# Branch projections of a four-mixer layer: whole-precision products against three passes of rounded parts and rests

## The chip, the core and the metric

The kernel runs on one core of one Trainium2 chip. The metric is the device time of one execution in microseconds (us). Before the change it is 1837.55 us, the median of 3 runs (1827.86 to 1841.9).

## What is computed

Two layers of a hybrid network over 384 tokens of 1024 channels (128 context tokens and 256 latent tokens, which share all weights). In each layer four mixers A to D (a long convolution, windowed attention, retention, latent attention) give y_a to y_d, of 256, 256, 512 and 256 channels. Each is projected to 1024 channels, gated, and the sum goes through an output projection. The change is in the projections of this part:

```python
gates = sigmoid(gate_cols.reshape(B, L, N_BRANCH, D))
merged = (gates[:, :, 0] * (y_a @ w_br_a) + gates[:, :, 1] * (y_b @ w_br_b)
          + gates[:, :, 2] * (y_c @ w_br_c) + gates[:, :, 3] * (y_d @ w_br_d))
x = layer_norm(ALPHA * x + g1 * (merged @ w_out))
```

## The kernel before

All work on a layer is cut into stages, listed once by `stages()`. Every engine walks this same list in order and does its own part of each stage, so an engine's queue is the order of the list, and an instruction that waits holds back everything behind it on its engine. Stages hand on to each other by semaphores: a PSUM bank is `filled` by TensorE (PE) and `drained` by the reader, and the eight banks are given out in turn, one to each product.

Channels come in eight blocks d = 0 to 7 of 128. The stage `br<d>` (PE, line 1353) makes the four branch products of block d: 2, 2, 4 and 2 matmuls of 128x128 weights by 128x384 activations, in F32, each into a bank of its own. VectorE (DVE) then merges: it multiplies each product by its gate (line 2592) and adds it to the block's sum (line 2595). A gate is a projection of the layer's input, in its own stage `gate<d><b>` (b = 0 to 3 for the branch): 8 x 3 matmuls (lines 977 to 979), taken through a sigmoid by ScalarE (ACT, line 1738). The gates of blocks 0 to 3 are made earlier, between the mixers. At the end of the mixers the list reads: `gate33`, `ycT` (the turn of y_c), `br0`, `br1`, `br2`, `br3`, `gate40` to `gate43`, `br4`, `gate50` to `gate53`, `br5`, and so on to `br7`, then `g1` and `out`.

Gates already use three passes. A unit of weights (128x1024) lies in a slot of `ring`. ACT copies it, rounded, to `u_hi` (`high_of_unit`, line 1830), DVE writes the rest, weight less rounded part, over the unit in its slot (`low_of_unit`, line 2289, `ring_lo` is the same memory as `ring`), and PE adds three products: rounded by rounded, rounded part by rest of the activations, rest by rounded. At which stage ACT and DVE split a unit is in the table `SPLIT_AT`: a unit is split at the first stage at which the unit two before it, whose `u_hi` place it takes, and the unit four before it, whose slot it takes, have been read. By it g40 (the weights of `gate40`) is split at the head of `br2`, g41 at `br3`, g50 at `gate43`, g51 at `br4`, g60 at `gate53`, g70 at `gate63`.

The mixers' units use four slots of `ring` in turn. The queue of SyncE (SP, line 923) issues a unit's load when the unit four before it has been read. The branch weights of block d are two units, `br<d>a` and `br<d>b`, of 128x640 each, and both count as read when the last product of `br<d>` is done. In order: g33, br0a, br0b, br1a, br1b, br2a, br2b, br3a, br3b, g40, g41, g42, g43, br4a, br4b, g50, g51. So g40 is loaded when `br2` is done, and g50 when `gate42` is done.

```python
            for name, us, js in stages():
                for u in SPLIT_AT.get(name, []):
                    high_of_unit(u)
```

These lines head the list on ACT, and the same with `low_of_unit` heads it on DVE. After `br7` the stage `g1` makes rows on PE (line 1081); ACT rounds the merged blocks to `x_hi` (line 2034), DVE writes their rests (line 2273), and `out` (lines 1368 to 1370) begins when ACT has drained the banks of `g1` (line 1813).

The outputs of the attention mixers (`oB0` to `oB2`, `oD0` to `oD2`) are copied from PSUM by DVE (line 2540), the four parts of y_c in `ycT` by ACT (line 2017).

Of the kernel before, what the change touches and what calls it, by code (L numbers as in the profile page):

```python
# [69 lines left out]
OUT_HELD = 4  # L70
BANKS = 8
# [147 lines left out]
SPLIT_AT = split_stages()  # L219
JOB_AT = {j: i for i, j in enumerate(JOBS)}  # L220
# [269 lines left out]
def build(nc, x_in, cond, units_ada, units_in, units_br, units_out, units_moe, params, hy_w3, ln_rows, router_w,  # L490
# [3 lines left out]
    with ExitStack() as ctx:  # L494
# [30 lines left out]
        rq = sb("rq", [P, 2, TOK])  # L525
        rv = sb("rv", [P, NT, 512])
        rg = sb("rg", [P, NT, 512])
        rqd = sb("rqd", [P, 2, 2, LS])
        kd = sb("kd", [P, 2, HEADS, 64])
        st_out = sb("st_out", [64, 2, HEADS * DV])  # L530
        qB = sb("qB", [P, 2, TOK])
        kB = sb("kB", [P, TOK])
        vB = sb("vB", [P, NT, P])
        rt_tmp = sb("rt_tmp", [P, 3, LS])
        yaT = sb("yaT", [P, 2, TOK])
# [10 lines left out]


# [138 lines left out]
        ycT = rv[:, :, :].rearrange("p a b -> p (a b)")[:, 0:4 * TOK].rearrange("p (a b) -> p a b", a=4)  # L686
# [29 lines left out]
        def nth(l, s, k):  # L716

            return l * per_layer[s.name] + k
# [67 lines left out]
        o_ready = sem("o_ready", 4)  # L786
# [18 lines left out]
        yb_ready, yd_ready = sem("yb_ready", 3), sem("yd_ready", 3)  # L805
# [146 lines left out]
        def _(pe):  # L952
# [178 lines left out]
            for name, us, js in stages():  # L1131
# [203 lines left out]
                elif name.startswith("br"):  # L1335
                    d = int(name[2])
                    if d == 0:
                        pe.wait_ge(ya_ready, nth(l, ya_ready, 1))
                        pe.wait_ge(yb_ready, nth(l, yb_ready, 3))
                        pe.wait_ge(o_ready, nth(l, o_ready, 4))  # L1340
                        pe.wait_ge(yd_ready, nth(l, yd_ready, 3))
                    pe.wait_ge(slot_loaded[slot_of(f"br{d}a")], loading(l, f"br{d}a"))
                    pe.wait_ge(slot_loaded[slot_of(f"br{d}b")], loading(l, f"br{d}b"))
                    wa, wb = ring[:, slot_of(f"br{d}a"), :, :], ring[:, slot_of(f"br{d}b"), :, :]
                    src = [yaT[:, 0, :], yaT[:, 1, :], ybT[:, 0, :], ybT[:, 1, :],
                           ycT[:, 0, :], ycT[:, 1, :], ycT[:, 2, :], ycT[:, 3, :], ydT[:, 0, :], ydT[:, 1, :]]
                    at = 0
                    for b, n in enumerate((2, 2, 4, 2)):
                        pe.wait_ge(drained[bank(f"br{d}{b}")], draining(l, f"br{d}{b}"))
                        o = psum[:, bank(f"br{d}{b}"), :]  # L1350
# [1534 lines left out]
```

## Time and profile before

| | us |
|---|---|
| median of 3 runs | 1837.55 |
| lowest, highest | 1827.86, 1841.9 |
| the profiled execution | 1837.38 |
| its span, first to last instruction | 1835.7 |
| TensorE matmul busy in the span | 1552.4 (85%) |
| VectorE busy | 901.6 (49%) |
| ScalarE busy | 720.1 (39%) |

The 1.7 us between the span and its execution lie around the program. All stretches below are in us from the span's start. The two layers run the same program; the rows are of the first, and the second repeats them some 901 us later.

### The profile page before, as it was taken

How to read it: one execution, taken by the hardware profiler on the slowest of the kernel's cores; microseconds unless marked ns; L12 is line 12 of the kernel's file. 1: busy time of each engine (PE TensorE's matmuls, PEld its weight loads, DVE VectorE, ACT ScalarE, POOL GpSimd, SP SyncE). 2: the span in 40 equal slices, each digit the busy share in tenths (PEclk: the TensorE clock that was granted, in tenths of full speed). 3: DMA queues.
4: the chain of work that ended last, by engine and by line, in shares of the span. 5: the costliest groups of instructions: out<-in, count | busy, mean ns of one | idle time of the engine just before them, and what ended most of it. 6: DMA issues, size and time to landing. Idle time of an engine off the chain costs nothing.

```text
span 1835.7 us, 29410 instructions
## 1 busy us (share of the span) xinstructions
PE 1552.4 (85%) x9368; PEld 1283.0 (70%) x9368; DVE 901.6 (49%) x1591; ACT 720.1 (39%) x1215; POOL 188.0 (10%) x224
## 2 busy tenths in 40 slices
PE   2899997989997589889769999898899957988884
PEld 1878896776886477667548888777768846766673
DVE  1654544333446543565737446334243465455756
ACT  2342425341233533455333533344312354344643
POOL 0001100000000352201000100000000004430010
PEclk9799897999999699999859999888999977999997
DMA  9322243442342236877172221434333503568740
GB/s 356 112 92 69 69 142 111 159 149 91 112 153 80 103 122 230 304 287 251 58 283 93 70 81 59 158 127 151 110 112 121 181 13 144 177 214 329 282 164 34
DMA packets 74442, 273.34 MB, mean 149 GB/s; under 512 B 9292, under 2 KB 9580, under 8 KB 72624
## 3 DMA queue, kind: packets, MB, share of 16 engines
q1 hardware_dynamic: 66384, 239.44, 37.7%
q0 software_dynamic: 7904, 31.98, 4.6%
q8 instruction: 80, 1.31, 0.3%
q14 instruction: 74, 0.61, 0.1%
HBM read 254.97 MB, written 17.76 MB: 149 GB/s over the span
## 4 chain that ended last, share of the span: by engine, by line
PE 57%; DVE 17%; DMA 9%; ACT 6%; issue 4%; DVEq 4%; ACTq 1%; SPq 1%; POOL 0%; POOLq 0%
PE psum L977 6%; PE psum L978 5%; PE psum L979 5%; PE psum L1353 4%; DMA ring<-units_ada 4%; DMA ring<-units_in 4%; PE psum L1533 3%; DVE ring_lo L2198 3%; PE psum L1474 2%; PE psum L1476 2%; PE psum L1475 2%; DVE ring_lo L2289 2%; PE psum L1512 2%; ACT w_hi L1747 2%; PE psum L1513 1%
## 5 line engine op out<-in xcount | busy, mean ns | idle before, releaser
L2289 DVE TENSOR_TENSOR ring_lo<-ring,u_hi 128x1024 fp32r<-128x1024 f32 x116 | 143.4, 1236 | 331.1 <-ACTq L1831 325.9
L977 PE MATMUL psum<-x_hi,u_hi 128*128 128x384 f32 x736 | 264.4, 359 | 23.0 <-DVEq L2291 14.1
L978 PE MATMUL psum<-x_lo,u_hi 128*128 128x384 f32 x736 | 254.5, 346 | 0.0
L979 PE MATMUL psum<-x_hi,ring_lo 128*128 128x384 f32 x736 | 254.2, 345 | 0.0
L1830 ACT ACTIVATE u_hi<-ring 128x1024 fp32r<-128x1024 f32 x116 | 122.7, 1058 | 269.6 <-DMA ring<-units_in 191.5
L977 PEld LDWEIGHTS psum<-x_hi,u_hi 128*128 128x128 f32 x736 | 145.1, 197 | 39.3 <-issue 16.0
L978 PEld LDWEIGHTS psum<-x_lo,u_hi 128*128 128x128 f32 x736 | 145.2, 197 | 1.6 <-issue 0.5
L979 PEld LDWEIGHTS psum<-x_hi,ring_lo 128*128 128x128 f32 x736 | 144.5, 196 | 0.0
L2198 DVE TENSOR_TENSOR ring_lo<-ring,w_hi 128x1024 fp32r<-128x1024 f32 x96 | 118.3, 1232 | 39.8 <-ACTq L1748 31.6
L1056 PE MATMUL psum<-ring,condS 128*32 128x128 f32 x1536 | 68.2, 319 | 60.9 <-DMA ring<-units_ada 60.9
L1747 ACT ACTIVATE w_hi<-ring 128x1024 fp32r<-128x1024 f32 x96 | 101.7, 1059 | 42.6 <-PE psum L1514 24.9
L1056 PEld LDWEIGHTS psum<-ring,condS 128*32 128x32 f32 x1536 | 46.2, 124 | 81.4 <-issue 80.7
L1512 PE MATMUL psum<-w_hi,hidT_hi 128*128 128x512 f32 x144 | 68.0, 472 | 40.7 <-DVEq L2200 31.9
L996 PE MATMUL psum<-u_hi,x_hi 128*128 128x256 f32 x288 | 84.9, 295 | 9.5 <-DVEq L2291 9.5
L1738 ACT ACTIVATE GR<-psum 128x384 f32<-128x384 f32 x64 | 31.4, 490 | 149.8 <-PE psum L979 147.8
L1474 PE MATMUL psum<-w_hi,xg_hi 128*128 128x512 f32 x192 | 79.3, 413 | 5.4 <-DVEq L2200 3.4
L997 PE MATMUL psum<-ring_lo,x_hi 128*128 128x256 f32 x288 | 82.8, 288 | 0.0
L998 PE MATMUL psum<-u_hi,x_lo 128*128 128x256 f32 x288 | 82.8, 287 | 0.0
L1533 PE MATMUL psum<-hot,rows_hi 128*128 128x256 f32 (+6 forms) x336 | 61.8, 294 | 21.6 <-DVEq L2724 12.3
L1476 PE MATMUL psum<-w_hi,xg_lo 128*128 128x512 f32 x192 | 77.5, 403 | 0.0
L1512 PEld LDWEIGHTS psum<-w_hi,hidT_hi 128*128 128x128 f32 x144 | 32.1, 223 | 55.5 <-issue 39.2
L1533 PEld LDWEIGHTS psum<-hot,rows_hi 128*128 128x128 f32 x336 | 49.5, 200 | 25.0 <-issue 12.8
(411 smaller groups left out, 3212.6 us busy)
## 6 DMA issues: line engine op xcount, KB each, us to landing
ring<-units_moe SPq DMA_DIRECT2D x132, 512.0 KB, 5.3
ring<-units_in SPq DMA_DIRECT2D x116, 512.0 KB, 3.5
ring<-units_ada SPq DMA_DIRECT2D x96, 512.0 KB, 4.6
R<-units_moe SPq DMA_DIRECT2D x60, 512.0 KB, 6.6
ring<-units_br SPq DMA_DIRECT2D x32, 320.0 KB, 2.9
ring<-units_out SPq DMA_DIRECT2D x16, 512.0 KB, 3.5
expert_out_rows<-RE POOLq DMA_DIRECT2D x12, 512.0 KB, 6.8
x_of_layer<-X POOLq DMA_DIRECT2D x2, 1536.0 KB, 10.7
```

Source lines behind the costliest of these rows:

```text
L977: mm(o, hi[:, c], x_hi[:, k, :], start=k == 0, stop=False)
L978: mm(o, hi[:, c], x_lo[:, k, :], start=False, stop=False)
L979: i = mm(o, lo[:, c], x_hi[:, k, :], start=False, stop=k == DT - 1)
L1056: i = mm(o[r, n * P:(n + 1) * P], condS[:, k, :], w[:, k, :], start=k < GROUPS, stop=k >= DT - GROUPS, skip_group_check=True)
L1474: mm(o, x_h, hi[:, w], start=first, stop=False, skip_group_check=True)
L1476: i = mm(o, x_l, hi[:, w], start=False, stop=last, skip_group_check=True)
L1512: mm(o, hidT_hi[:, n, f, :], hi[:, c], start=f == 0, stop=False, skip_group_check=True)
L1533: i = mm(o, a[:, t, k * P:(k + 1) * P], hot[c][:, t, 0:CHUNK_W[c]], start=n == 0, stop=n == len(steps) - 1)
L1747: F(w_hi[:, m % HI_SLOTS, :], slot(s), ACT.Copy)
L1830: F(u_hi[:, n % 2, :], ring[:, slot_of(u), :, :].rearrange("p a b -> p (a b)"), ACT.Copy)
L2198: V.tensor_tensor(rest(s), slot(s), w_hi[:, m % HI_SLOTS, :].bitcast(F32), ALU.subtract)
L2289: V.tensor_tensor(ring_lo[:, slot_of(u), :], ring[:, slot_of(u), :, :].rearrange("p a b -> p (a b)"), u_hi[:, n % 2, :].bitcast(F32), ALU. ...
```

## The change

The branch products become three passes like the gates'. Mixer outputs are written as a rounded part (ACT) and a rest (DVE). The attention outputs and y_c are taken from PSUM twice, first by ACT, then by DVE, which now drains the bank; y_a is split in one piece, its rounded part at the head of ACT's stage `qD`, its rest at DVE's stage `vD`. Each unit of branch weights is split in two, rounded part to `br_hi` (four places), rest over the unit in `ring`. The table `BRANCH_SPLIT_AT` says where: block 0 at `ycT`, 1 at `br0`, 2 at `br1`, 3 at `br2`, and block d from 4 on at `gate<d>3`. In each of these stages the branch split stands behind the unit split of `SPLIT_AT`. PE waits for `br_lo_ready` and, in block 0, for each mixer's rest where it first needs it.

```diff
+BRANCH_SPLIT_AT = {"ycT": 0, **{(f"br{d - 1}" if d < 4 else f"gate{d}3"): d for d in range(1, DT)}}
...
                     d = int(name[2])
-                    if d == 0:
-                        pe.wait_ge(ya_ready, nth(l, ya_ready, 1))
-                        pe.wait_ge(yb_ready, nth(l, yb_ready, 3))
-                        pe.wait_ge(o_ready, nth(l, o_ready, 4))
-                        pe.wait_ge(yd_ready, nth(l, yd_ready, 3))
-                    pe.wait_ge(slot_loaded[slot_of(f"br{d}a")], loading(l, f"br{d}a"))
-                    pe.wait_ge(slot_loaded[slot_of(f"br{d}b")], loading(l, f"br{d}b"))
...
                     at = 0
-                    for b, n in enumerate((2, 2, 4, 2)):
+                    for b, (n, hi, lo, ready, count) in enumerate((
+                            (2, ya_hi, ya_lo, ya_lo_ready, 1), (2, yb_hi, yb_lo, yb_lo_ready, NT),
+                            (4, yc_hi, yc_lo, yc_lo_ready, 4), (2, yd_hi, yd_lo, yd_lo_ready, NT))):
+                        if d == 0:
+                            pe.wait_ge(ready, nth(l, ready, count))
                         pe.wait_ge(drained[bank(f"br{d}{b}")], draining(l, f"br{d}{b}"))
...
                         for k in range(n):
-                            w = (wa if at < 5 else wb)[:, at % 5, :]
-                            i = mm(o[:, 0:TOK], w, src[at], start=k == 0, stop=k == n - 1)
+                            m = 2 * d + at // 5
+                            pe.wait_ge(br_lo_ready, nth(l, br_lo_ready, m + 1))
+                            c = slice(at % 5 * P, (at % 5 + 1) * P)
+                            w_h, w_l = br_hi[:, m % BR_HELD, c], ring_lo[:, slot_of(f"br{d}{'ab'[at // 5]}"), c]
+                            mm(o, w_h, hi[:, k, :], start=k == 0, stop=False)
+                            mm(o, w_h, lo[:, k, :], start=False, stop=False)
+                            i = mm(o, w_l, hi[:, k, :], start=False, stop=k == n - 1)
...
+            def high_of_branch(d):
+
+                if d == 0:
+                    act.wait_ge(outs_stored, nth(l, outs_stored, 6 * 16))
+                    act.wait_ge(filled[bank("rsb")], filling(l, "rsb"))
+                if d >= 2:
+                    act.wait_ge(filled[bank(f"br{d - 2}3")], filling(l, f"br{d - 2}3"))
+                for x in range(2):
+                    u = f"br{d}" + "ab"[x]
+                    act.wait_ge(slot_loaded[slot_of(u)], loading(l, u))
+                    F(br_hi[:, (2 * d + x) % BR_HELD, :],
+                      ring[:, slot_of(u), :, :].rearrange("p a b -> p (a b)")[:, 0:5 * P], ACT.Copy)
+                    act.drain().then_inc(br_hi_ready, 1)
+
             for name, us, js in stages():
                 for u in SPLIT_AT.get(name, []):
                     high_of_unit(u)
+                if name in BRANCH_SPLIT_AT:
+                    high_of_branch(BRANCH_SPLIT_AT[name])
...
+                elif name[:2] in ("oB", "oD"):
...
+                    F(out[:, :, k * P:(k + 1) * P], psum[:, bank(name), 0:256].rearrange("p (a b) -> p a b", a=2), ACT.Copy)
+                    act.drain().then_inc(ready, 1)
...
+            def low_of_branch(d):
+
+                for x in range(2):
+                    m, s = 2 * d + x, slot_of(f"br{d}" + "ab"[x])
+                    dve.wait_ge(br_hi_ready, nth(l, br_hi_ready, m + 1))
+                    V.tensor_tensor(ring_lo[:, s, 0:5 * P], ring[:, s, :, :].rearrange("p a b -> p (a b)")[:, 0:5 * P],
+                                    br_hi[:, m % BR_HELD, :].bitcast(F32), ALU.subtract)
+                    dve.drain().then_inc(br_lo_ready, 1)
+
             for name, us, js in stages():
                 if name != "hy":
                     for u in SPLIT_AT.get(name, []):
                         low_of_unit(u)
+                if name in BRANCH_SPLIT_AT:
+                    low_of_branch(BRANCH_SPLIT_AT[name])
...
+                elif name == "ycT":
+                    for k in range(4):
+                        dve.wait_ge(yc_hi_ready, nth(l, yc_hi_ready, k + 1))
+                        V.tensor_tensor(yc_lo[:, k, :], psum[:, bank(js[k]), 0:TOK], yc_hi[:, k, :].bitcast(F32),
+                                        ALU.subtract).then_inc(drained[bank(js[k])], 1)
+                        dve.drain().then_inc(yc_lo_ready, 1)
```

VectorE at the stage `br2`, before the change. The first row is the rest of g40, the others are the start of the merge of block 2 (R holds the merged sums, GR the gates).

```order
L2289 TENSOR_TENSOR ring_lo<-ring,u_hi 128x1024 [waits u_hi_ready]
L2587 REGISTER_ALU
L2591 REGISTER_ALU [waits gate_ready]
L2592 TENSOR_TENSOR R<-psum,GR 128x384 [waits bank_filled3]
L2591 REGISTER_ALU
L2592 TENSOR_TENSOR RE<-psum,GR 128x384 [waits bank_filled4]
```

The same place after the change.

```order
L2333 TENSOR_TENSOR ring_lo<-ring,u_hi 128x1024 [waits u_hi_ready]
L2342 TENSOR_TENSOR ring_lo<-ring,br_hi 128x640 [waits br_hi_ready] x2
L2655 REGISTER_ALU
L2659 REGISTER_ALU [waits gate_ready]
L2660 TENSOR_TENSOR R<-psum,GR 128x384 [waits bank_filled3]
L2659 REGISTER_ALU
L2660 TENSOR_TENSOR RE<-psum,GR 128x384 [waits bank_filled4]
```

The two rests of br3 now stand between the rest of g40 and the merge of block 2.

ScalarE from the last sigmoid of block 4's gates, before the change: rounded part of g50, sigmoid of `gate43`, rounded part of g51.

```order
L1738 ACTIVATE GR<-psum 128x384 [waits bank_filled5,merged_ready]
L1827 REGISTER_ALU
L1830 ACTIVATE u_hi<-ring 128x1024 [waits bank_filled5,slot_loaded0]
L1738 ACTIVATE GR<-psum 128x384 [waits bank_filled6,merged_ready]
L1830 ACTIVATE u_hi<-ring 128x1024 [waits bank_filled6,slot_loaded1]
```

The same place after the change.

```order
L1755 ACTIVATE GR<-psum 128x384 [waits bank_filled5,merged_ready]
L1844 REGISTER_ALU
L1847 ACTIVATE u_hi<-ring 128x1024 [waits bank_filled5,slot_loaded0]
L1861 REGISTER_ALU
L1864 REGISTER_ALU [waits bank_filled6]
L1865 ACTIVATE br_hi<-ring 128x640 [waits slot_loaded2]
L1865 ACTIVATE br_hi<-ring 128x640 [waits slot_loaded3]
L1755 ACTIVATE GR<-psum 128x384 [waits bank_filled6,merged_ready]
L1847 ACTIVATE u_hi<-ring 128x1024 [waits bank_filled6,slot_loaded1]
```

The two rounded parts of br4 stand behind that of g50 and ahead of the sigmoid of `gate43`.

## Rows read from the trace of the kernel before

**Rows 1.** Chain that ended last, 415 to 560: start us, us, what

```profile
444.56 3.78 DMA ring<-units_in
448.36 1.06 ACT u_hi L1830
449.47 1.22 DVE ring_lo L2289
450.97 0.56 DVE R L2592
...
454.59 0.56 DVE R L2595
...
548.81 0.56 DVE R L2595
```

**Rows 2.** PE in order of time: start us, us, instruction, [idle before <-releaser]

```profile
423.21 2.92 PE L1353 MATMUL psum<-yaT,ring 128*128 128x384 f32 x4 [2.39 <-ACTq L2018]
...
431.33 1.45 PE L1353 MATMUL psum<-yaT,ring 128*128 128x384 f32 x4
...
437.78 1.45 PE L1353 MATMUL psum<-yaT,ring 128*128 128x384 f32 x4
...
451.58 0.45 PE L977 MATMUL psum<-x_hi,u_hi 128*128 128x384 f32 x1 [0.74 <-DVE R L2592]
...
453.28 0.33 PE L977 MATMUL psum<-x_hi,u_hi 128*128 128x384 f32 x1
...
453.80 0.33 PE L977 MATMUL psum<-x_hi,u_hi 128*128 128x384 f32 x1
...
456.73 0.44 PE L977 MATMUL psum<-x_hi,u_hi 128*128 128x384 f32 x1 [0.69 <-DVEq L2291]
...
462.51 0.45 PE L977 MATMUL psum<-x_hi,u_hi 128*128 128x384 f32 x1 [1.34 <-DVEq L2291]
...
470.94 1.45 PE L1353 MATMUL psum<-yaT,ring 128*128 128x384 f32 x4
...
551.54 0.50 PE L1368 MATMUL psum<-u_hi,x_hi 128*128 128x512 f32 x1 [1.14 <-DVEq L2274]
```

**Rows 3.** ACT in order of time, `ycT` and `gate43`

```profile
420.15 0.49 ACT L2017 ACTIVATE rv<-psum 128x384 f32<-128x384 f32 x1
420.81 0.49 ACT L2017 ACTIVATE rv<-psum 128x384 f32<-128x384 f32 x1 [0.17 <-issue]
...
470.55 1.06 ACT L1830 ACTIVATE u_hi<-ring 128x1024 fp32r<-128x1024 f32 x1 [3.02 <-DMA ring<-units_in]
```

**Rows 4.** SP's queue in order of time, from `gate42` on

```profile
467.10 11.46 SPq L923 DMA_DIRECT2D ring<-units_in  x4
```

**Rows 5.** The page, part 6: out<-in, count, KB each, median us to landing

```profile
ring<-units_br SPq DMA_DIRECT2D x32, 320.0 KB, 2.9
```

**Rows 6.** Instructions of the tile x_hi: duration ns min/median/max, first and last start

```profile
L2034 ACT ACTIVATE x_hi<-R x16: 522/523/526, 542.3 to 1450.7; 128x384 fp32r<-128x384 f32 x16
```

**Rows 7.** Instructions of the tile m_lo, columns as above

```profile
L2273 DVE TENSOR_TENSOR m_lo<-R,x_hi x16: 557/558/560, 543.6 to 1471.8; 128x384 fp32r<-128x384 f32 x16
```

**Rows 8.** A stretch: us, busy by engine (PE first), PEclk the granted clock, DMA share, GB/s

```profile
423.00:426.40 3.40, 3.19 (x5) 1.85 (x6) 0.23 (x1) 0.00 (x0) 0.00 (x0) 0.50 0.02 5
```

**Rows 9.** Another stretch, PE alone: us, busy, PEclk, DMA share, GB/s

```profile
631.80:638.00 6.20, 6.18 (x29) 0.50 0.99 384
```

**Rows 10.** PE in order of time, a restart in the expert stage

```profile
631.82 1.01 PE L1533 MATMUL psum<-hot,rows_hi 128*128 128x256 f32 x3 [6.18 <-DVEq L2724]
```

**Rows 11.** PE in order of time, `gate13`, behind the scores of `sB2`

```profile
316.82 0.44 PE L977 MATMUL psum<-x_hi,u_hi 128*128 128x384 f32 x1 [2.58 <-ACT RE L1967]
```

**Rows 12.** ACT in order of time, the split of g32 behind `oD1`

```profile
396.23 1.06 ACT L1830 ACTIVATE u_hi<-ring 128x1024 fp32r<-128x1024 f32 x1 [2.37 <-DMA ring<-units_in]
```

**Rows 13.** DVE in order of time, `oB1` and `oD1`

```profile
310.77 0.42 DVE L2540 COPY ybT<-psum 128x256 f32<-128x256 f32 x1 [3.28 <-PE psum L1122]
...
397.06 0.42 DVE L2540 COPY ydT<-psum 128x256 f32<-128x256 f32 x1 [2.53 <-PE psum L1122]
```

More of the change, by code:

```diff
@@ L70 @@
 OUT_HELD = 4
+BR_HELD = 4
 BANKS = 8
@@ L525, in build @@
         rq = sb("rq", [P, 2, TOK])
+        rv_at = nc.sbuf_base
         rv = sb("rv", [P, NT, 512])
         rg = sb("rg", [P, NT, 512])
+        br_hi_at = nc.sbuf_base
         rqd = sb("rqd", [P, 2, 2, LS])
@@ L530, in build @@
         st_out = sb("st_out", [64, 2, HEADS * DV])
+        assert nc.sbuf_base - br_hi_at >= 4 * BR_HELD * 5 * P
+        qB_at = nc.sbuf_base
         qB = sb("qB", [P, 2, TOK])
@@ L1998, in _ @@
                     act.drain().then_inc(dT_ready, 1)
-                elif name == "qD":
-                    for h in range(HEADS):
-                        act.wait_ge(filled[bank(js[h])], filling(l, js[h]))
-                        F(qD[0:QK, h, :], psum[:, bank(js[h]), :][0:QK, 0:TOK], ACT.Copy).then_inc(drained[bank(js[h])], 1)
-                        act.drain().then_inc(qD_ready, 1)
                 elif name == "kD":
@@ L2013, in _ @@
                         act.drain().then_inc(vD_ready, 1)
+                elif name[:2] in ("oB", "oD"):
+                    k = int(name[2])
+                    out, ready = (yb_hi, yb_hi_ready) if name[1] == "B" else (yd_hi, yd_hi_ready)
+                    act.wait_ge(filled[bank(name)], filling(l, name))
+                    if name == "oB0":
+                        act.wait_ge(filled[bank("kr")], filling(l, "kr"))
+                    F(out[:, :, k * P:(k + 1) * P], psum[:, bank(name), 0:256].rearrange("p (a b) -> p a b", a=2), ACT.Copy)
+                    act.drain().then_inc(ready, 1)
+                elif name == "qD":
+                    act.wait_ge(ya_ready, nth(l, ya_ready, 1))
+                    F(ya_hi[:], yaT[:], ACT.Copy)
+                    act.drain().then_inc(ya_hi_ready, 1)
+                    for h in range(HEADS):
+                        act.wait_ge(filled[bank(js[h])], filling(l, js[h]))
+                        F(qD[0:QK, h, :], psum[:, bank(js[h]), :][0:QK, 0:TOK], ACT.Copy).then_inc(drained[bank(js[h])], 1)
+                        act.drain().then_inc(qD_ready, 1)
                 elif name == "ycT":
@@ L2016, in _ @@
                         act.wait_ge(filled[bank(js[k])], filling(l, js[k]))
-                        F(ycT[:, k, :], psum[:, bank(js[k]), :][:, 0:TOK], ACT.Copy).then_inc(drained[bank(js[k])], 1)
-                        act.drain().then_inc(o_ready, 1)
+                        F(yc_hi[:, k, :], psum[:, bank(js[k]), 0:TOK], ACT.Copy)
+                        act.drain().then_inc(yc_hi_ready, 1)
                 elif name == "out":
@@ L2537, in _ @@
                     t = int(name[2])
-                    out, ready = (ybT, yb_ready) if name[1] == "B" else (ydT, yd_ready)
-                    dve.wait_ge(filled[bank(name)], filling(l, name))
-                    V.tensor_copy(out[:, :, t * P:(t + 1) * P], psum[:, bank(name), 0:256].rearrange("p (a b) -> p a b", a=2)).then_inc(drained[bank(name)], 1)
+                    hi, lo, high, ready = ((yb_hi, yb_lo, yb_hi_ready, yb_lo_ready) if name[1] == "B"
+                                           else (yd_hi, yd_lo, yd_hi_ready, yd_lo_ready))
+                    c = slice(t * P, (t + 1) * P)
+                    dve.wait_ge(high, nth(l, high, t + 1))
+                    V.tensor_tensor(lo[:, :, c], psum[:, bank(name), 0:256].rearrange("p (a b) -> p a b", a=2),
+                                    hi[:, :, c].bitcast(F32), ALU.subtract).then_inc(drained[bank(name)], 1)
                     dve.drain().then_inc(ready, 1)
```

25 lines of the change are left out of this document (18 added, 7 removed).

## The prediction

> **What bounds the kernel now.** I read the engines' busy times first: PE matmuls fill 85% of the span. Then the chain that ended last, in the stretch from `ycT` to `out`: it should show whether the branch products are on the path, and they are, back to back from 423.21. Where it leaves PE, it goes through the load of g40 (444.56, 3.78 us), ACT's rounding (1.06), DVE's rest (1.22) and DVE's merge of block 2 [rows 1]. So in this stretch PE sets the pace, and behind `br2` a load with two splits runs close beside it. Third, PE in order of time, for rates and for idle time [rows 2]. Two blocks start 6.45 us apart (431.33, 437.78): one block is 10 F32 products of 0.645 us. A gate's product of three passes takes 0.52 us (453.28 to 453.80, same 128x384 shape). And PE is idle in few places: 2.39 us ahead of `br0`, then 0.74, 0.69 and 1.34 us ahead of `gate40`, `gate41` and `gate42`, which wait for DVE. Gates run without idle time from there to `br4` at 470.94.
>
> **The products.** Ten products of three passes at 0.52 us are 5.20 us a block in place of 6.45, 1.25 less for each of 8 blocks in each of 2 layers. That is the gain, if the splits are ready when PE wants them.
>
> A rule of the Trainium skill (page "FP8 and Floating Point Precision", section "TensorE Precision Notes") says that a true F32 product is four passes through the array. By it a block of three would take 0.75 x 6.45 = 4.84 us, 0.36 less than the gates' row gives, and the sum below would end 5 us lower (seven blocks, two layers), near 1860. The gates' row is the same shape and form as the new passes, so the row decides.
>
> **The splits.** A branch unit has 640 columns. ACT copies 384 in 0.52 [rows 6] and 1024 in 1.06 [rows 1], so 640 in 0.74; DVE's rest takes 0.56 [rows 7] and 1.22 [rows 1], so 0.82. Between dependent neighbours ACT loses 0.17 [rows 3]; for DVE I take 0.2, an estimate from the 0.28 us between 449.47+1.22 and 450.97 [rows 1]. What matters is not this work (16 units: 12 us on ACT, 13 on DVE a layer) but where it is queued.
>
> **Block 0.** ACT starts `ycT` at 420.15 [rows 3]. It now makes br0a and br0b first (to 421.8), then y_c's four parts in steps of 0.66, the last to 424.4. DVE follows: rests of br0 to 422.8, rests of y_c to 425.8. PE starts y_a and y_b at about 421.9, 1.3 us earlier than before (423.21), stops after four products, and takes up y_c at 425.9. Six products remain, 3.1 us, so block 0 ends at 429.0 at the full clock, against 431.33. Before, the idle time of 2.39 us brought the granted clock to 0.50 for 423.0 to 426.4 [rows 8], the lower of two levels, 1.2 instead of 2.4 GHz, which costs 1.7 us. After, idle times of about 1.0 and 1.9 us surround the first products; with the same loss the end is 430.7. Gain 0.6 to 2.3, I take 1.4.
>
> **Blocks 1 to 3.** Block 1's units lie ready. Block 2's are loaded when `br0` is done: 0.3 to the issue, 2.9 to land [rows 5], 0.74, 0.2 and 0.82 make 5.0 us, just inside the 5.2 us of `br1`. Block 3's split is the trap. On ACT and on DVE it stands behind that of g40, and g40's slot comes free only when `br2` has been read. So with `br2` done at T (444.23 before, 437.78 + 6.45): load issued T+0.33, landed and rounded T+5.2, rest of g40 done T+6.5 (449.47 + 1.22 = 450.69) [rows 1], rest of br3a at T+7.5, PE at T+7.6. Before, `br3` started at T. Nothing else stands ahead of `br3` in PE's queue that could run: 7.6 us of idle PE. Behind br3's rests on DVE waits the merge of block 2 (4.2 us, 450.97 to 454.59 + 0.56 [rows 1]); it runs beside `br3`, and g41 and g42 are split in time, so the three waits of 0.74, 0.69 and 1.34 us go: 2.77 saved. What is late in their place is `br3` itself. After an idle time of 6.18 us PE ran 6.2 us at 0.50 clock [rows 9, 10]; half of that, 3.1 us, is lost. Together, up to the end of `gate43`: -1.4 - 3 x 1.25 + 7.6 - 2.77 + 3.1 = +2.8 us a layer. Without any clock loss in it and with 2.3 for block 0 it would be -1.2; with all of `br3` at half clock (5.2) and 0.6 for block 0, +5.7.
>
> **Blocks 4 to 6.** The split of block d stands at `gate<d>3`, behind g50 (g60, g70). Its load is issued when `gate42` is done, 467.10 [rows 4]; ACT rounds from 470.55 to 471.61 [rows 3], DVE's rest then runs to 472.9, that of br4a from 473.1 to 473.9. PE could start `br4` at 474.0; before, it started at 470.94. So 3.06 us idle for 1.25 us gained: +1.8, three times, +5.4 a layer. Idle times of 2.39 and 2.58 us [rows 2, 11] are in the trace, and after the first the clock stood at 0.50 for 3.4 us (loss 1.7) [rows 8]; 3.06 us is longer. I take 1.5 for each, 4.5 a layer, between 0 and 5.1.
>
> **Block 7.** At `gate73` no other unit is split, so `br7` is ready in time and 1.25 us shorter. But `out` starts (551.54) behind DVE's last addition (548.81) and the roundings and drains after it [rows 1, 2]; DVE had its own queue ahead of that merge, and the chain names DVE, not PE. So nothing is gained, PE's idle time ahead of `out` grows from 1.14 to 2.4 us, and the clock may fall: 0 to 1.7, I take 1.0.
>
> **Mixer outputs.** ACT now waits at each attention output, then DVE subtracts. At `oB1` DVE's copy of 0.42 us [rows 13] becomes a copy and a subtraction in series, about 0.5 more ahead of the scores that `gate13` waits for [rows 11]. At `oD1` the split of g32 (396.23 [rows 12]) falls behind a product that is ready at 397.06 [rows 13], 1.4 us later; DVE's maxima stand behind it, but two gates cover that. The rests of y_a (0.96) stand beside matmuls. 0.3 a layer, bounds 0 and 2.0.
>
> **Sum.** 2.8 + 5.4 + 4.5 + 1.0 + 0.3 = 14.0 us a layer, 28 in all. On the profiled execution's 1837.4 us (0.2 under the median) that is 1865. Low ends: -1.2 + 5.4 = 4.2 a layer, 1846. High ends: 5.7 + 5.4 + 5.1 + 1.7 + 2.0 = 19.9 a layer, 1877.
>
> **The rivals.**
> First, the clock holds: the idle times are there, but TensorE stays at the higher level. For it: idle times of 0.69 to 1.34 us left the next matmuls at full rate. Against it: 2.39 us did not [rows 2, 8]. Time 1846, up 0.5%.
> Second, faster: the splits are hidden, as for the gates. The mechanism would be that g40 and g50 land and are split before PE reaches `br3` and `br4`, so that no branch rest waits; it decides if their chain is shorter than one block (5.2 us) and one gate (4.2). Then only products count: 2.3 + 3.75 + 2.77 + 3.75 = 12.6 a layer at most, 1812; with block 0 at 0.6 and the three waits kept, 1821. Against it: the chains measure 7.6 and 7.2 us (467.10 - 0.3 to 474.0), and the load cannot start earlier, since its slot is still being read.
> Third, ACT's new waits at the six attention outputs hold up splits and exponentials behind them: 6 x 1.4 = 8.4 a layer in place of 0.3, 1881. For it: ACT's queue is strict and PE waits for ACT at `gate13`. Against it: ACT is idle ahead of most of what follows (2.37 us ahead of g32).
>
> **How the numbers follow.** Forecast 0.72, clock holds 0.15, faster 0.05, third rival 0.08. 1% is 18 us, about what a measurement of this kernel can tell from no change: over 1% slower is above 1856. The forecast gives that in 9 cases of 10, the third rival always, the first hardly: 0.65 + 0.08 + 0.01 = 0.74. Faster takes 0.04, the rest 0.22. The range 1846 to 1877 holds the first rival's time and the forecast's bounds.
>
> **What would show it.** In the profile after: a block of branch products 5.2 us long at clock 1.00; PE idle some 7 us ahead of `br3` and 3 us ahead of `br4`, `br5` and `br6`, released by DVE's branch rest; none ahead of `br7`; clock 0.50 behind these idle times; no wait ahead of `gate41` and `gate42`; `out` starting as long after the sigmoid of `gate73` as before. I am wrong if PE runs from `br2` into `br3` without a break, if passes take much more or less than 0.173 us, or if most of the added time lies in the attention stages.

## The result and the profile after

The changed kernel takes 1871.44 us, the median of 4 runs (1867.81 to 1872.47), against 1839.18 us for the kernel before in the runs beside it. The ratio is 1.0172, with a 95% interval from 1.0136 to 1.0207: slower by 1.4 to 2.1%. The profiled execution took 1867.81 us, its span 1866.3 us. TensorE's matmuls are busy for 1545.8 us, 6.6 us less than before, and yet the span is 30.6 us longer. So the time was not added as work on TensorE but as waiting, and behind the waits some matmuls ran at the lower clock.

The chain that ended last, in the changed kernel (start in us, duration, what), around `br3`, around `br4` and ahead of `out`:

```profile
443.59 0.19 PE psum L1370
443.94 3.50 DMA ring<-units_in
447.46 1.06 ACT u_hi L1847
448.57 1.22 DVE ring_lo L2333
449.92 0.82 DVE ring_lo L2342
450.82 0.69 PE psum L1368
...
470.31 3.48 DMA ring<-units_in
473.82 1.06 ACT u_hi L1847
474.93 1.23 DVE ring_lo L2333
476.35 0.83 DVE ring_lo L2342
477.25 0.45 PE psum L1368
...
561.53 0.56 DVE R L2663
562.20 1.23 DVE ring_lo L2309
563.62 0.56 DVE m_lo L2317
564.26 0.50 PE psum L1385
```

Before, the chain ran from the load of g40 through ACT and DVE into the merge of block 2 [rows 1], while TensorE worked on `br3`. Now it leaves TensorE at the end of `br2`, goes through the load of g40 (443.94), its rounding, its rest (L2333, the rest of a unit) and then the rest of br3a (L2342, the rest of branch weights), and only there comes back to TensorE. The same four links stand ahead of `br4` at 470.31 to 477.25, with g50 in front.

TensorE in order of time, the rows of the changed kernel that answer to [rows 2]: the first row of some blocks (start, duration, engine, line, operation, tiles, shape; in brackets the idle time ahead and its releaser):

```profile
425.79 0.44 PE L1368 MATMUL psum<-ya_hi,br_hi 128*128 128x384 f32 x1 [1.23 <-DVEq L2344]
429.81 0.44 PE L1368 MATMUL psum<-yc_hi,br_hi 128*128 128x384 f32 x1 [1.65 <-DVEq L2645]
...
433.08 0.34 PE L1368 MATMUL psum<-ya_hi,br_hi 128*128 128x384 f32 x1
...
438.35 0.33 PE L1368 MATMUL psum<-ya_hi,br_hi 128*128 128x384 f32 x1
...
450.82 0.69 PE L1368 MATMUL psum<-ya_hi,br_hi 128*128 128x384 f32 x1 [7.05 <-DVEq L2344]
...
477.25 0.45 PE L1368 MATMUL psum<-ya_hi,br_hi 128*128 128x384 f32 x1 [2.94 <-DVEq L2344]
...
503.96 0.44 PE L1368 MATMUL psum<-ya_hi,br_hi 128*128 128x384 f32 x1 [2.99 <-DVEq L2344]
...
530.63 0.44 PE L1368 MATMUL psum<-ya_hi,br_hi 128*128 128x384 f32 x1 [2.96 <-DVEq L2344]
...
552.64 0.34 PE L1368 MATMUL psum<-ya_hi,br_hi 128*128 128x384 f32 x1
...
564.26 0.50 PE L1385 MATMUL psum<-u_hi,x_hi 128*128 128x512 f32 x1 [2.62 <-DVEq L2318]
```

The reader is to see three things. The product block is shorter: 433.08 to 438.35 is 5.27 us, against 6.45 [rows 2]. Four blocks are late by 7.05, 2.94, 2.99 and 2.96 us, and each time the releaser is the line that signals a branch rest (L2344). `br7` has no idle time ahead of it, and the one ahead of `out` has grown from 1.14 to 2.62 us.

Third, the clock. The changed kernel in five stretches behind idle times (length, busy time and instructions of PE, PEld, DVE, ACT and POOL, granted clock, DMA share, GB/s):

```profile
450.80:453.70 2.90, 2.88 (x9) 2.88 (x10) 2.29 (x4) 1.04 (x1) 0.00 (x0) 0.50 0.02 6
...
477.50:481.10 3.60, 3.60 (x13) 3.60 (x13) 2.47 (x3) 1.06 (x1) 0.00 (x0) 0.53 0.02 5
504.80:508.40 3.60, 3.60 (x13) 3.60 (x12) 2.38 (x4) 0.81 (x1) 0.00 (x0) 0.53 0.03 5
530.60:534.10 3.50, 3.47 (x20) 3.47 (x21) 2.38 (x3) 1.17 (x2) 0.00 (x0) 1.00 0.02 6
564.20:567.70 3.50, 3.44 (x15) 2.85 (x16) 0.77 (x1) 2.98 (x5) 0.00 (x0) 1.00 0.95 339
```

TensorE ran at 1.2 instead of 2.4 GHz for 2.9 us after `br3` began and for 3.4 us each in `br4` and `br5`. In `br6`, behind the same idle time of 2.96 us, and in `out` it ran at full clock.

To compare kernels I cut the first layer at fixed marks: the start of ACT's sigmoid of `gate33`, the first product of each block and the first of `out`. All are starts read from the timelines. "Before 2" and "after 2" are the second profiles of the two kernels, taken among the experiments below, which are named here by their numbers (there is no 8). Lengths in us:

| kernel | sigmoid to br1 | br1 to br2 | br2 to br3 | br3 to br4 | br4 to br5 | br5 to br6 | br6 to br7 | br7 to out | sum |
|---|---|---|---|---|---|---|---|---|---|
| before | 11.79 | 6.45 | 6.45 | 26.71 | 23.09 | 23.09 | 23.09 | 11.32 | 132.0 |
| before 2 | 10.22 | 6.45 | 6.45 | 26.57 | 23.09 | 23.09 | 23.09 | 11.34 | 130.3 |
| after | 9.79 | 5.27 | 12.48 | 26.43 | 26.70 | 26.67 | 22.01 | 11.62 | 141.0 |
| after 2 | 9.79 | 5.27 | 12.47 | 27.57 | 25.14 | 26.67 | 23.57 | 11.62 | 142.1 |
| 1, branch split first | 9.79 | 5.27 | 6.05 | 25.66 | 21.93 | 21.93 | 21.93 | 11.62 | 124.2 |
| 2, first at br2 | 9.79 | 5.27 | 5.98 | 28.86 | 26.56 | 26.70 | 22.04 | 11.62 | 136.8 |
| 3, first at gates | 9.79 | 5.27 | 12.57 | 24.81 | 21.93 | 21.93 | 21.93 | 11.62 | 129.9 |
| 4, outputs alone | 8.08 | 6.45 | 6.45 | 26.16 | 23.09 | 23.09 | 23.09 | 11.34 | 127.8 |
| 7, two edits more | 9.78 | 5.27 | 6.11 | 23.64 | 21.93 | 21.93 | 21.93 | 9.61 | 120.2 |
| 10, two edits on before | 10.22 | 6.45 | 6.45 | 23.12 | 23.09 | 23.09 | 23.09 | 9.94 | 125.5 |

The second layer repeats these sums within 0.6 us. With both layers and both profiles of each kernel, this stretch takes 131.2 us before and 141.4 after: 10.2 us more a layer, 20.5 in all. The two spans of after are 30.8 us longer on average than the two of before; what lies outside the stretch is taken up below.

### The profile page after: what moved, and what is told of

The parts are those of the page before. It is cut to its first block, busy times and chain, and to the rows that moved or that the text cites. A ratio compares the mean times of both kernels' runs of the same rounds, so it can differ in the third digit from the quotient of the medians.

```text
span 1866.3 us, 30004 instructions
## 1 busy us (share of the span) xinstructions
PE 1545.8 (83%) x9528; PEld 1317.9 (71%) x9528; DVE 934.8 (50%) x1633; ACT 750.5 (40%) x1261; POOL 188.1 (10%) x224
## 4 chain that ended last, share of the span: by engine, by line
PE 56%; DVE 17%; DMA 10%; ACT 6%; issue 4%; DVEq 4%; ACTq 1%; SPq 1%; POOL 0%; POOLq 0%
PE psum L995 5%; DMA ring<-units_in 5%; PE psum L996 5%; PE psum L997 5%; DMA ring<-units_ada 4%; PE psum L1550 3%; DVE ring_lo L2242 3%; PE psum L1491 2%; DVE ring_lo L2333 2%; PE psum L1493 2%; PE psum L1492 2%; PE psum L1529 2%; PE psum L1368 2%; PE psum L1530 1%; PE psum L1531 1%
## 5 line engine op out<-in xcount | busy, mean ns | idle before, releaser
L2333 DVE TENSOR_TENSOR ring_lo<-ring,u_hi 128x1024 fp32r<-128x1024 f32 x116 | 143.4, 1236 | 322.6 <-ACTq L1848 318.2
L1764 ACT ACTIVATE w_hi<-ring 128x1024 fp32r<-128x1024 f32 x96 | 101.7, 1060 | 41.8 <-PE psum L1531 24.6
L1529 PEld LDWEIGHTS psum<-w_hi,hidT_hi 128*128 128x128 f32 x144 | 31.8, 221 | 57.2 <-issue 37.9
```

The lines of the kernel that those rows point to most:

```text
L1529: mm(o, hidT_hi[:, n, f, :], hi[:, c], start=f == 0, stop=False, skip_group_check=True)
L1764: F(w_hi[:, m % HI_SLOTS, :], slot(s), ACT.Copy)
L2333: V.tensor_tensor(ring_lo[:, slot_of(u), :], ring[:, slot_of(u), :, :].rearrange("p a b -> p (a b)"), u_hi[:, n % 2, :].bitcast(F32), ALU. ...
```

## The experiments

My theory was that the order of the splits costs the time: where a unit and branch weights are split in one stage, the unit stands first and its load is late. The rival was that the time sits in the products, the mixer outputs or the clock as such. Ratios are to the kernel before, timed beside each run.

**1. Branch weights first in every stage.** On ACT, and the same with the rests on DVE:

```diff
+                if name in BRANCH_SPLIT_AT:
+                    high_of_branch(BRANCH_SPLIT_AT[name])
                 for u in SPLIT_AT.get(name, []):
                     high_of_unit(u)
-                if name in BRANCH_SPLIT_AT:
-                    high_of_branch(BRANCH_SPLIT_AT[name])
```

> In every stage that splits both, ACT and DVE now split the branch weights ahead of the unit. Theory A, the order of the two splits costs the time: the idle times of TensorE before br3 (7.05 us) and br4 to br6 (2.94, 2.99, 2.96 us) go, and with them the stretches at half clock behind them (1.4 + 1.7 + 1.7 us lost in the first layer), 20.7 us a layer; against that the waits ahead of gate40 to gate42 come back, 2.8 us as before the change plus the 1.25 us by which br3 is now shorter, 4.0 us. So 16.7 us less a layer, about 1838 us. Theory B, the time sits in the products, the mixer outputs or the clock as such: at most 5 us a layer goes, 1861 us or more. If the units now come too late in their place, waits of some 1.8 us ahead of gate50, gate60 and gate70 take over half of it, 1855 us.

Measured: 1838.96 us, ratio 0.9999 (0.9974 to 1.0023), 32 us less than the changed kernel. TensorE in this kernel, every idle time over 0.6 us between the first and the last of these rows except that ahead of y_c:

```profile
424.22 0.44 PE L1368 MATMUL psum<-ya_hi,br_hi 128*128 128x384 f32 x1 [1.22 <-DVEq L2344]
...
442.83 0.44 PE L1368 MATMUL psum<-ya_hi,br_hi 128*128 128x384 f32 x1 [0.62 <-DVEq L2344]
...
449.11 0.44 PE L995 MATMUL psum<-x_hi,u_hi 128*128 128x384 f32 x1 [0.75 <-DVE R L2660]
...
454.25 0.44 PE L995 MATMUL psum<-x_hi,u_hi 128*128 128x384 f32 x1 [0.68 <-DVEq L2335]
...
460.03 0.45 PE L995 MATMUL psum<-x_hi,u_hi 128*128 128x384 f32 x1 [1.33 <-DVEq L2335]
...
545.90 0.50 PE L1385 MATMUL psum<-u_hi,x_hi 128*128 128x512 f32 x1 [2.62 <-DVEq L2318]
```

The 7.05 us before `br3` are down to 0.62 (block 3's own load is just not in time), the three idle times of 3 us are gone, and the waits ahead of `gate40` to `gate42` are back at 0.75, 0.68 and 1.33 us, as before the change. Undoing the order of two calls takes back the whole loss. The experiment also shows that the load of g40 and what follows it set the pace up to `gate43`: from `br2` to `br4` this kernel needs 6.05 + 25.66 = 31.7 us, the changed kernel 38.9 and the kernel before 33.2, where two blocks of shorter products should have made it 2.4 us less. One thing does not fit: this kernel's stretch from the sigmoid to `out` is 7 us a layer shorter than before the change (124.2 against 131.2 in the mean), 14 us in all, and yet its median time is no lower. As much is lost somewhere else, which is taken up below.

**2 and 3. The same edit at one kind of stage alone**, at `br2`, and at `gate43`, `gate53` and `gate63` (on ACT; DVE alike). The diff is that of experiment 2; in experiment 3 the condition is that the name begins with "gate":

```diff
+                first = name in BRANCH_SPLIT_AT and name == "br2"
+                if first:
+                    high_of_branch(BRANCH_SPLIT_AT[name])
                 for u in SPLIT_AT.get(name, []):
                     high_of_unit(u)
-                if name in BRANCH_SPLIT_AT:
+                if name in BRANCH_SPLIT_AT and not first:
                     high_of_branch(BRANCH_SPLIT_AT[name])
```

> Branch weights ahead of the unit at br2 alone; at gate43, gate53 and gate63 the unit stays first. Theory A: before br3 the idle time of 7.05 us and 1.4 us of half clock go, 4.0 us of waits ahead of gate40 to gate42 come: 4.5 us less a layer, 1862 us, with the three idle times of 3 us unchanged. Theory B: 1869 to 1872 us.

> Branch weights ahead of the unit at gate43, gate53 and gate63 alone; at br2 the unit stays first. Theory A: three idle times of 3 us and two stretches at half clock go, 8.9 + 3.4 = 12.3 us a layer, 1847 us, with the 7 us before br3 unchanged. If only the idle times count and the clock does not, 17.8 us in two layers, 1853 us. Theory B: 1861 us or more.

Measured: at `br2` alone 1860.19 us, 1.0108 (1.0072 to 1.0144); at the gates alone 1848.76 us, 1.0057 (1.0034 to 1.0080). In parts of the time before (1839 us) the first takes off 0.0064 or 11.8 us (forecast 9), the second 0.0115 or 21.1 us (forecast 24.6), together 33; both at once, in experiment 1, took off 31.8. The two losses are separate and, within the intervals, add up. The table shows it in the trace: each edit shortens its own columns and leaves the other's as they were, but for the column from `br3` to `br4` in experiment 2, which grows, as the waits ahead of the gates come back.

**4. The mixer outputs alone.** The branch weights are not split (both calls of experiment 1 go), and the products are:

```diff
-                            mm(o, w_h, hi[:, k, :], start=k == 0, stop=False)
-                            mm(o, w_h, lo[:, k, :], start=False, stop=False)
-                            i = mm(o, w_l, hi[:, k, :], start=False, stop=k == n - 1)
+                            i = mm(o, ring[:, slot_of(u), at % 5, :], hi[:, k, :].bitcast(F32), start=k == 0, stop=k == n - 1)
```

> Only the mixer outputs are as after the change, rounded part by ACT and rest by DVE. The branch weights are not split, and the branch products are whole-precision products of the weights by the rounded parts; the rests are left out of the products. Theory A, the 3.75 us that the first layer's attention stages lost are a chance of load landings and clock, and the 0.5 us of the second layer are the cost: about 1 us slower than the kernel before, less 0.6 us a layer that block 0 gains by starting y_a and y_b early, so within 2 us of it. Theory B, the outputs cost what the first layer shows: 2 x 3.75 us, 1846 us.

Measured: 1838.35 us, 0.9992 (0.9966 to 1.0017): within 2 us, as theory A had it, but by two larger terms that cancel. TensorE at `br0`:

```profile
424.42 1.46 PE L1367 MATMUL psum<-ya_hi,ring 128*128 128x384 f32 x4
425.71 1.45 PE L1367 MATMUL psum<-yb_hi,ring 128*128 128x384 f32 x4
427.42 2.85 PE L1367 MATMUL psum<-yc_hi,ring 128*128 128x384 f32 x8 [0.25 <-DVEq L2638]
430.10 1.45 PE L1367 MATMUL psum<-yd_hi,ring 128*128 128x384 f32 x4
431.39 1.45 PE L1367 MATMUL psum<-ya_hi,ring 128*128 128x384 f32 x4
```

The idle time of 2.39 us ahead of `br0` [rows 2] is gone, since TensorE waits for each mixer where it needs it and has y_a and y_b to do. From the sigmoid to `out` the kernel takes 4.2 us less than the first profile of before and 2.5 less than the second. That gain is part of the change and has nothing to do with three passes. What takes it back lies outside this stretch; experiments 6, 9, 11 and 12 look for it in the attention stages.

**5. Both kernels profiled once more**, unchanged (before 2 and after 2).

> The kernel before, unchanged, profiled once more. In the first profile the stretch from out to the second layer's first gate took 550.8 us and from the second out to the end 382.9 us; in the five kernels with changes it took 552 to 563 and 387 to 393 us, though no edit touches these stages. Theory A, chance of one execution: here both come out up to 10 us longer too, at more half clock. Theory B, the change lengthens them: again 550 to 551 and 382 to 384 us.

> The changed kernel once more. Theory A: the two stretches behind out scatter by some us around 555.1 and 387.3 us, while from gate33 to out the same 141 us as before in each layer, within 1.5 us; the attention stages from the first gate to gate33 (221.5 and 218.8 us) come out between 216 and 222 us. Theory B: within 1 us of the first profile everywhere.

Measured, in single executions: 1841.02 and 1871.97 us. The stretch of the change repeats as expected (142.1 us against 141.0). For the stages without an edit neither theory is met in full. The first gate's sigmoid to `gate33`'s took 217.7 and 218.3 us in the two layers of before, 219.6 and 218.6 in before 2, 221.5 and 218.8 in after, 219.2 and 221.8 in after 2. From `out` to the second layer's first sigmoid it was 550.8 and 552.0 us before, 555.1 and 554.1 after; from the second `out` to the end 382.9 and 385.1 before, 387.3 and 388.8 after. The kernel of experiment 10, which has no three passes, took 556.3 and 388.4 there, so lengths like those of after do not need the change; but before 2 came out only 1.2 and 2.2 us longer than before, not the up to 10 that theory A allowed. `br0` in before 2, TensorE's row and the window behind it:

```profile
426.68 1.55 PE L1353 MATMUL psum<-yaT,ring 128*128 128x384 f32 x4 [2.40 <-ACTq L2018]
```

```profile
426.60:430.00 3.40, 3.32 (x10) 2.01 (x11) 0.99 (x2) 0.00 (x0) 0.00 (x0) 1.00 0.02 5
```

The idle time is the same 2.4 us, but behind it the clock stood at 1.00, not at 0.50 as in [rows 8]. After 2, behind its idle times ahead of `br3` to `br6` of 7.04, 2.99, 2.93 and 2.94 us:

```profile
449.20:454.60 5.40, 5.36 (x17) 5.36 (x18) 4.55 (x8) 1.05 (x1) 0.00 (x0) 0.50 0.01 3
476.80:480.30 3.50, 3.49 (x20) 3.49 (x21) 2.38 (x3) 1.15 (x2) 0.00 (x0) 1.00 0.02 6
503.50:507.00 3.50, 3.50 (x16) 3.50 (x15) 2.44 (x4) 0.09 (x1) 0.00 (x0) 0.68 0.00 0
530.20:533.70 3.50, 3.50 (x14) 3.50 (x13) 2.83 (x4) 0.07 (x1) 0.00 (x0) 0.59 0.00 0
```

Here it is `br4` that kept its clock, and `br3`, `br5` and `br6` that lost it. One and the same idle time does not always cost clock.

**6. Attention outputs by DVE alone, first try.** Experiment 1 with `oB0` to `oD2` copied once, rounded, by DVE; ACT's branch for them is taken out.

> Branch weights split first everywhere, as in e1_branch_first, and the six attention outputs are taken from PSUM once, by DVE, as a rounded part alone; their rests are left out, and the second pass of y_b and y_d multiplies the rounded part again. Theory A, taking them twice costs 0.5 us a layer at most: 1838 us, within 2 us of e1_branch_first. Theory B, ACT's turn at these outputs is what eats the 8 us a layer that e1_branch_first gains between gate33 and out by its profile: 1831 us or less.

Measured: 1833.69 us, 0.9971 (0.9953 to 0.9989), 0.0028 or 5 us below experiment 1, between the two theories. The second pass doubles y_b and y_d here, so 9, 11 and 12 repeat the question with the rests kept on DVE.

**7. Two edits more on experiment 1.** The rest of g40 goes behind the merge of block 2 on DVE, and TensorE waits for the banks of `out` one pair at a time:

```diff
+LOW_AT = {**SPLIT_AT, "br2": [], "br3": SPLIT_AT["br2"] + SPLIT_AT["br3"]}
...
-                    for u in SPLIT_AT.get(name, []):
+                    for u in LOW_AT.get(name, []):
                         low_of_unit(u)
...
-                    for j in js:
-                        pe.wait_ge(drained[bank(j)], draining(l, j))
                     def out_product(k, t):
+                        if k == 0:
+                            for j in js[2 * t:2 * t + 2]:
+                                pe.wait_ge(drained[bank(j)], draining(l, j))
```

> As e1_branch_first, with two edits more: DVE makes the rest of g40 behind the merge of block 2, not ahead of it, and in out TensorE waits for each pair of banks where it first needs it, not for all six at the start. Theory A: the waits ahead of gate41 and gate42 (0.68 and 1.33 us) go, the idle time of 2.62 us ahead of out falls to 0.5, and the half clock behind it (1.7 us) goes: 5.8 us less a layer than e1_branch_first, 1827 us. Theory B, out then waits for ACT's roundings and DVE's rests of the output weights inside, and gate40 waits for the later rest of g40: 1835 to 1839 us.

Measured: 1826.57 us, 0.9927 (0.9901 to 0.9954). TensorE, the only idle times over 0.6 us left in it from `gate40` to `out`:

```profile
452.14 0.43 PE L996 MATMUL psum<-x_hi,u_hi 128*128 128x384 f32 x1 [1.36 <-DVEq L2337]
...
544.29 0.49 PE L1387 MATMUL psum<-u_hi,x_hi 128*128 128x512 f32 x1 [0.61 <-DVEq L2666]
```

`out` no longer stands behind ACT's drains of the banks of `g1`, which are behind the last rounding in ACT's queue; it waits for the last merge alone. One wait ahead of the gates is left of three.

**9. The same with the attention outputs by DVE alone**, rests kept; ACT's branch for them is taken out, and on DVE:

```diff
-                    dve.wait_ge(high, nth(l, high, t + 1))
+                    dve.wait_ge(filled[bank(name)], filling(l, name))
+                    if name == "oB0":
+                        dve.wait_ge(filled[bank("kr")], filling(l, "kr"))
+                    V.tensor_copy(hi[:, :, c], psum[:, bank(name), 0:256].rearrange("p (a b) -> p a b", a=2))
+                    dve.drain().then_inc(high, 1)
                     V.tensor_tensor(lo[:, :, c], psum[:, bank(name), 0:256].rearrange("p (a b) -> p a b", a=2),
```

> As e7_best, with the six attention outputs made by DVE alone, first the rounded part, then the rest, so that ACT no longer waits for them. Theory A, ACT's wait at these outputs costs the attention stages some 2.5 us a layer: 5 us less than e7_best, a ratio to the kernel before of 0.990. Theory B, it is the second reading of the bank that costs, on whichever engine, or chance: the same as e7_best, 0.993, or 1 us a layer more by DVE's added copies of 0.42 us.

Measured: 1823.82 us, 0.9897 (0.9869 to 0.9924), 0.0030 below experiment 7; the intervals of the two overlap.

**10. The two edits of experiment 7 on the kernel before.**

> The kernel before, with whole-precision branch products, and only the two additional edits of e7_best: the rest of g40 behind the merge of block 2, and TensorE's waits for the banks of out one pair at a time. Theory A, they are worth here what the waits were: of 2.77 us ahead of gate40 to gate42 some 2.0 go, of 1.14 us ahead of out some 0.6: 2.6 us a layer, 5 us in all, 0.997; then the three passes in good order make up the rest of e7_best's gain. Theory B, the two edits alone make e7_best's gain: 0.993.

Measured: 1832.05 us, 0.9942 (0.9924 to 0.9961), 10.7 us less, twice what I expected. All three waits ahead of the gates went, and the one ahead of `out` too: the table has 3.5 us less from `br3` to `br4` and 1.4 less from `br7` to `out`. So most of experiment 7's 0.0073 comes from these two edits, not from three passes. I had underrated them.

**11 and 12. Attention outputs by DVE alone in the changed kernel and in experiment 4**, with the diff of experiment 9.

> The changed kernel with one part undone: the six attention outputs are taken from PSUM by DVE alone, rounded part, then rest; ACT has no turn there. Theory A, ACT's turn costs the attention stages 2.5 us a layer: 5 us less than the changed kernel, a ratio to the kernel before of 1.0145. Theory B, the attention stages of the changed kernel were only a chance: 1.017, as the changed kernel.

> As e4_outputs_alone (no split of branch weights; whole-precision products by the rounded parts, the rests left out), with the six attention outputs taken by DVE alone. Theory A: 5 us less than e4_outputs_alone, a ratio of 0.9965. Theory B: 0.999, as there.

Measured: 1866.82 us, 1.0153 (1.0117 to 1.0188), and 1829.55 us, 0.9940 (0.9917 to 0.9964). Taking ACT's turn away lowers the ratio in all four pairs: by 0.0028 (1 and 6), 0.0030 (7 and 9), 0.0019 (the changed kernel and 11) and 0.0052 (4 and 12, where the intervals no longer touch). Their mean is 0.0032, 5.9 us or 3 us a layer. Three of the four pairs have intervals that overlap, and experiment 6 leaves the rests out, so this is a mean with some 2 us a layer of uncertainty either way (an estimate: the half-widths of the eight intervals, added as squares).

The traces show one place for it, at `oB0`. ACT from the sigmoid of `gate10` to that of `gate11`, before and after the change, and DVE in experiment 11:

```profile
283.00 0.49 ACT L1738 ACTIVATE GR<-psum 128x384 f32<-128x384 f32 x1
...
290.35 1.06 ACT L1830 ACTIVATE u_hi<-ring 128x1024 fp32r<-128x1024 f32 x1
...
301.18 0.49 ACT L1738 ACTIVATE GR<-psum 128x384 f32<-128x384 f32 x1
```

```profile
282.22 0.49 ACT L1755 ACTIVATE GR<-psum 128x384 f32<-128x384 f32 x1
...
289.59 0.38 ACT L2048 ACTIVATE yb_hi<-psum 128x256 fp32r<-128x256 f32 x1
290.19 1.06 ACT L1847 ACTIVATE u_hi<-ring 128x1024 fp32r<-128x1024 f32 x1 [0.22 <-issue]
...
301.10 0.49 ACT L1755 ACTIVATE GR<-psum 128x384 f32<-128x384 f32 x1
```

```profile
284.94 0.42 DVE L2591 CAST yb_hi<-psum 128x256 fp32r<-128x256 f32 x1 [1.84 <-PE psum L1140]
285.49 0.42 DVE L2593 TENSOR_TENSOR yb_lo<-psum,yb_hi 128x256 fp32r<-128x256 f32 x1
```

ACT's copy of the output stands ahead of the rounding of the next unit, which begins 7.97 us after the sigmoid of `gate10` instead of 7.35. What hangs on that rounding comes later too, and the sigmoid of `gate11` follows after 18.88 us instead of 18.18. This is the same in every profile: 18.87 to 18.89 us in the 14 layers with ACT's turn (after, after 2, 1, 2, 3, 4, 7), 18.18 to 18.20 in the 14 without it (before, before 2, 6, 9, 10, 11, 12). So 0.7 us a layer is shown. In experiment 11 DVE has both readings done at 285.91 us, 4.2 us after `gate10`'s sigmoid, and the second one costs 0.55 us there. At `oD1` the rounding of g32 also falls behind the output: it starts at 401.85 us, 0.6 us after ACT's copy, where before it stood at 396.23 [rows 12], 0.8 us ahead of DVE's copy [rows 13]. But the delay is taken back within a gate: from `gate30`'s sigmoid to `gate31`'s it is 1.09 us longer in the first layer than before, from there to `gate32`'s 1.12 us shorter.

The rest of the 3 us is not located. From the first gate's sigmoid to `gate33`'s a layer took 220.0 us on average in the 14 layers with ACT's turn, 217.0 in the 8 of 6, 9, 11 and 12, and 219.4 in the 6 of before, before 2 and 10, where DVE copied the outputs once. Of the 2.9 us between the first two, before rounding, 1.0 lies between the sigmoids of `gate00` and `gate01`, ahead of all six outputs, where no kernel differs and a layer took 10.2 to 14.9 us. No run separates the six outputs, and why the DVE version comes out below the kernel before is not settled.

## Why the prediction was right, and which of its terms were not

The sign, the place and the mechanism of the main loss were as forecast: idle time ahead of `br3` to `br6`, released by DVE's branch rest behind a unit's split whose load is late. Experiment 1 confirms it: with nothing changed but that order, the loss goes. The forecast of 1865 was 6 us short of the median and 3 short of the profiled execution. That is nearer than its terms deserve, and so partly luck: its errors have opposite signs. For the stretch from the sigmoid to `out` they gave 12.7 us a layer, and it is 10.2; outside it they gave 1.3 a layer (the outputs, and the clock behind `out`), and it is 5, of which 0.9 is that clock, 0.7 is found at the outputs, and the rest is not located.

- **Products**: forecast 5.20 us a block, measured 5.27, 1.18 less than before. The rule of the Trainium skill that was weighed there (page "FP8 and Floating Point Precision", section "TensorE Precision Notes": true F32 is four passes), by which a block was estimated at 4.84, does not hold for this gain; the gates' row did.
- **Block 0**: forecast a gain of 1.4, bounds 0.6 and 2.3. Measured 2.0 against the first profile of before and 0.4 against the second. The difference is the half clock behind the 2.4 us in before, which I took as given and which came in one of its two profiles. The two idle times after, 1.23 and 1.65 us, cost no clock.
- **Bubble before br3**: forecast 7.6, measured 7.05. The load landed in 3.50 us instead of 3.78 [rows 1] and was issued 0.17 us after `br2`, not 0.33; that is 0.44 of the 0.55.
- **Bubbles before br4 to br6**: forecast 3.06, measured 2.94, 2.99 and 2.96.
- **Waits ahead of gate40 to gate42**: forecast to go, and they went.
- **Clock**: forecast 3.1 + 4.5 + 1.0 = 8.6 us a layer. This is the step that was mis-sized in the stretch. Half of the time at half clock in the two profiles of after, each layer alone, is 4.8, 4.8, 7.8 and 7.9 us, on average 6.3. Of this 0.9 a layer lies behind the start of `out`, outside the stretch. After `br3` it was 2.9 to 6.1 us of half clock in place of 6.2, and after `br4` to `br6` a loss of 1.7 us in two cases of three or one of three, not of 1.5 in each.
- **Block 7**: forecast no gain. `out` starts 11.62 us after `br7` instead of 11.32, its idle time is 2.62 (forecast 2.4), and the clock fell behind it in after 2 but not in after.
- **Mixer outputs**: forecast 0.3 a layer, bounds 0 and 2.0. This term was too small as well: 0.7 a layer is shown at `oB0` alone, where the prediction had expected 0.5 at `oB1`. Undoing ACT's turn takes off 3 us a layer by the four timed pairs, but the profiles of after are only 0.9 above those of the kernels in which DVE copied the outputs once (220.3 against 219.4, from the first gate to `gate33`). So its full size stays open between 0.7 and some 3. The third rival had the kind of delay right, a split on ACT behind the wait for an output, but its 1.4 us at each of six outputs is not there: one output shows 0.7, and at `oD1` the delay is covered, as the prediction said.

In the first profile alone the attention stages had lost 3.7 us in the first layer and 0.5 in the second. Two unit loads landed late in that layer. From its issue by SP to the start of its rounding on ACT, g21's took 5.6 us, 1.4 more than in the first profile of before, and g23's 6.7 against 5.6. But in the first layers of the other kernels the same two took anything from 4.2 to 6.0 and from 5.5 to 7.6 us, and experiment 1, with 6.0 and 6.6, needed only 219.0 us for these stages. So late loads do not explain the 3.7 us by themselves, and one profile does not show what the change costs there.

What stays open: of the 30.8 us between the mean spans, 20.5 lie in the stretch of the change and 3.5 in the attention stages of the two layers. The other 6.8 lie in stages that no edit touches. Single executions scatter there by as much (550.8 to 562.6 us and 382.9 to 392.6 over all profiles), experiment 10 shows lengths like those of after without the change, and the profiles are too few to say whether any of it belongs to the change. The timed medians suggest that some of it does. I take each kernel's ratio times 1839 us and subtract what its two stretches from the sigmoid to `out` differ from before: an estimate of what it loses outside the stretch, each uncertain by 4 to 7 us. It is 11, 14, 9, 14 and 9 us in the changed kernel and experiments 1, 2, 3 and 7 (branch weights split, ACT's turn), 8, 4 and 7 in 6, 9 and 11 (split, outputs by DVE), 5 in 4 and -5 in 12 (no split), and 1 in 10. So kernels that split the branch weights seem to lose 6 to 11 us more outside the stretch, though that split stands in no stage there. No profile locates it, and the cause is open.

The three passes themselves, in good order, are worth little: in the stretch they gain 5.3 us a layer, 10.6 in all (experiment 7 against 10), but the two ratios differ by 0.0015 only, 3 us, with ACT's turn at the outputs in 7. Experiment 9, with DVE's outputs, stands 0.0045 below experiment 10, 8 us, and the ends of their intervals touch. Part of that is the early start of block 0, which whole-precision products can have as well (experiments 4 and 12). Whole-precision products with that start, DVE's outputs and both edits were not tried. The fastest kernel of the study is experiment 9, at 0.9897 of the time before.

## What to carry to other kernels

Where one queue makes two things in one stage, ask of each when its input lands and when it is wanted: here the wanted one waited 7 us behind one whose buffer could not even be loaded before the work in front of it was read. A faster product gains less where a chain of load, rounding, rest and merge sets the pace (from `br2` to `br4` in experiment 1, 1.5 us of 2.4); look for the waits at its ends first, as two edits of a few lines gained 10.7 us without any faster product. And take a difference between two profiles only where several profiles of unchanged kernels agree on that stretch.

## What was not expected of the hardware

Whether the clock fell after an idle time of TensorE could not be told from its length over a wide range. Counted over the profiles of this study from the sigmoid of `gate33` to the start of `out`: behind idle times of about 7 us (7.0 to 7.1) it stood at the lower level for 2.9 to 6.2 us in 8 of 8 cases. Behind 2.8 to 3.0 us, ahead of `br4` to `br6`, it fell in 15 of 24, behind the 2.4 us ahead of `br0` in 2 of 6, behind the 2.3 to 2.6 us ahead of `out` in 9 of 14, and behind the 1.1 to 1.7 us ahead of products, gates and `out` in none of some 60. Nor was it even between places: in the eight layers with all three, it fell ahead of `br5` in 8, ahead of `br4` in 3 and ahead of `br6` in 4, and never ahead of both `br4` and `br6`. Where it fell, an idle time of 3 us cost 1.7 us more, so a forecast should price it by its share of cases, not as certain, and neighbouring cases are not independent.

A product of three passes is 0.527 us (a block of ten 5.27) and a whole-precision one 0.645 us in the same place, a ratio of 0.82: the passes save less than a fifth of the matmul time, and the splits of weights that they ask for took ACT 1.57 and DVE 1.77 us in block 0.
